# Building the slot table of a routed expert layer with one-hot matmuls instead of 64 indirect writes

**Trace summary.** One profiled execution on the slowest core, in us unless ns is written; L12 is line 12 of the kernel. 1 busy time (PEld: TensorE's weight loads), 2 busy tenths in 40 slices (PEclk: granted clock), 3 DMA queues, 4 the chain that ended last, 5 costly groups with the idle time before them and its releaser, 6 DMA issues.

```text
span 2460.0 us, 34908 instructions
## 1 busy us (share of the span) xinstructions
PE 2268.0 (92%) x10428; PEld 1733.6 (70%) x10428; DVE 1764.7 (72%) x1956; ACT 1339.8 (54%) x1718; POOL 994.4 (40%) x614
## 2 busy tenths in 40 slices
PE   2899999788899998999499999999999999999997
PEld 2687777544466665774278788888888888888886
DVE  7314666688532334474589999999999999999997
ACT  4213534588510112220167777777777777787875
POOL 1000000277410000115646655665666655555554
PEclk9899999899999999989799999999999999999999
DMA  7021011000223334122367777798887544543343
GB/s 276 18 69 35 26 44 52 14 1 1 93 79 106 103 94 159 52 95 104 116 253 230 245 219 218 237 319 299 268 250 237 177 124 131 190 123 89 97 148 111
DMA packets 138797, 338.18 MB, mean 137 GB/s; under 512 B 30257, under 2 KB 77361, under 8 KB 115953
## 3 DMA queue, kind: packets, MB, share of 16 engines
q1 hardware_dynamic: 99872, 269.82, 30.6%
q0 software_dynamic: 38864, 67.55, 12.4%
HBM read 542.04 MB, written 77.79 MB: 252 GB/s over the span
## 4 chain that ended last, share of the span: by engine, by line
PE 72%; DVE 8%; issue 6%; ACT 6%; POOL 4%; DMA 4%; SPq 0%; DVEq 0%; POOLq 0%; ACTq 0%
PE ps L645 67%; PE ps L856 4%; ACT tmp L931 3%; POOL slot_table L1883 3%; DMA gate_up<-in_w_e_up 2%; DMA region<-in_w_ada 1%; ACT region L931 1%; PE ps L874 1%; DVE tmp L1282 1%; DVE gate_up_parts L1744 1%; DVE rows_low L1738 1%; DVE gate_parts L1532 1%; DMA region<-in_w_out 0%; DVE down_low L1725 0%; POOL keep_low L1843 0%
## 5 line engine op out<-in xcount | busy, mean ns | idle before, releaser
L645 PE MATMUL ps<-gate_up_parts,rows_high 128*128 128x512 f32 x2032 | 643.6, 398 | 15.0 <-DVE rows_low L1738 15.0
L1744 DVE TENSOR_TENSOR gate_up_parts<-gate_up,gate_up_parts 128x2048 fp32r<-128x2048 f32 x256 | 576.9, 2294 | 3.8 <-ACT gate_up_parts L1158 3.8
L1158 ACT CAST gate_up_parts<-gate_up 128x2048 fp32r<-128x2048 f32 x256 | 476.2, 1911 | 47.2 <-DMA out_rows<-region 39.0
L645 PEld LDWEIGHTS ps<-gate_up_parts,rows_high 128*128 128x128 f32 x2032 | 375.7, 190 | 91.3 <-issue 13.7
L645 PE MATMUL ps<-gate_up_parts,rows_low 128*128 128x512 f32 x1016 | 400.5, 394 | 0.0
L645 PE MATMUL ps<-region 128*128 128x512 f32 (+10 forms) x1392 | 354.6, 467 | 33.0 <-ACT region L931 14.6
L1907 POOL DMA_INDIRECT out_rows<-region,tmp x127 | 277.6, 2185 | 201.2 <-issue 84.5
L1918 POOL TENSOR_TENSOR down_low<-region,down_high 128x1024 fp32r<-128x1024 f32 x127 | 308.2, 2427 | 7.1 <-issue 3.1
L645 PEld LDWEIGHTS ps<-region 128*128 128x128 f32 (+3 forms) x1392 | 149.2, 169 | 206.1 <-issue 153.6
L1896 POOL DMA_INDIRECT region<-h_rows,tmp x128 | 137.3, 1072 | 304.9 <-PE ps L856 258.0
L1173 ACT CAST down_high<-region 128x1024 fp32r<-128x1024 f32 x254 | 253.3, 1047 | 1.0 <-DMA region<-in_w_e_down 1.0
(11 more groups left out here) (279 smaller groups left out, 3874.7 us busy)
## 6 DMA issues: line engine op xcount, KB each, us to landing
gate_up<-in_w_e_gate SPq DMA_DIRECT2D x128, 1024.0 KB
gate_up<-in_w_e_up SPq DMA_DIRECT2D x128, 1024.0 KB
region<-in_w_e_down SPq DMA_DIRECT2D x127, 1024.0 KB
region<-in_w_in SPq DMA_DIRECT2D x36, 512.0 KB, 4.2
region<-in_w_ada SPq DMA_DIRECT2D x64, 256.0 KB, 2.7
region<-in_w_ada SPq DMA_DIRECT2D x4, 2048.0 KB, 16.1
region<-in_x SPq DMA_DIRECT2D x16, 512.0 KB, 13.6
out_rows<-region SPq DMA_DIRECT2D x9, 512.0 KB, 2.6
```

The costliest lines, as they stand in the source:

```text
L645: return pe.matmul(o, l, r, start=start, stop=stop, skip_group_check=skip)
L1158: act.copy(gu_hi[b][:, :, ks, :], e_gu[b][:, :, ks, :]).then_inc(w_hi, 1)
L1744: dve.tensor_tensor(gu_lo[b][:, :, ks, :], e_gu[b][:, :, ks, :], gu_hi[b][:, :, ks, :].bitcast(F32), ALU.subtract).then_inc(w_lo, 1)
```

**Old kernel.**

- median of three runs: 2465.03 us
- profiled execution: 2461.97 us, span 2460.0 us
- TensorE busy: 2268.0 us (92%)
- VectorE, ScalarE, GpSimd busy: 1764.7, 1339.8, 994.4 us
- 64 indirect writes of the slot table: 1122.2 us (first start) to 1214.5 us (last start)
- granted clock, 1090 to 1110 us: 0.65
- granted clock, 1122 to 1164.5 us: 1.00
- granted clock, 1197 to 1225 us: 0.50

**Task.**

```python
scores = jax.nn.sigmoid(h @ w_router)
choice = scores + router_bias
...
_, idx = lax.top_k(jnp.where(expert_mask, choice, -jnp.inf), TOP_K)      # 8 of 64 experts
sel = jnp.take_along_axis(scores, idx, axis=1)
gates = sel / jnp.sum(sel, axis=1, keepdims=True) * ROUTED_SCALE
...
dest = pad_start[e_sorted] + rank
slot_tok = jnp.full((n_slots,), T, jnp.int32).at[dest].set(flat_tok[order])
slot_w = jnp.zeros((n_slots,), jnp.float32).at[dest].set(flat_w[order])
...
def expert_block(acc, inp):
    tok, w, e = inp
    rows = h_pad[tok]
    y = swiglu(rows, w_gate[e], w_up[e], w_down[e])
    return acc.at[tok].add((y * w[:, None])), None
...
ffn = swiglu(h2, w_s_gate[l], w_s_up[l], w_s_down[l]) + routed_experts(...)
```

**Patch.** The table in HBM, its padding, the 64 indirect writes and the load are gone. For each assignment column, a one-hot of its row is multiplied with a one-hot of its tile that carries the token (less 1024), the high part of the gate and its low part. 64 matmuls, in sixteen jobs `tb` of four, add all of it up in PSUM bank 7, which the ring doesn't use; VectorE then adds 1024 to the token, and the two gate parts to each other. VectorE makes the one-hots and the gates, ScalarE the products with the high part, GpSimd the products with the token and the low part, each with two buffers. Two `tb` jobs follow each of the seven later shared-expert jobs, and two follow the first pair of down jobs. The second tile's first weight load now waits for the last `tb` job, as its buffer holds the one-hots.

```diff
@@ the list of jobs
                 job("pos")
                 job("cnt")
                 job("eid")
+            else:
+                job("tb", 2 * n - 2)
+                job("tb", 2 * n - 1)
         for t in range(TT):
             for half in range(2):
                 job("sd", t, half)
+            if t == 0:
+                job("tb", 2 * TT - 2)
+                job("tb", 2 * TT - 1)
@@ SyncE: first weight loads
             for b in range(2):
+                if b:
+                    wait_filled(sp, "tb", 2 * TT - 1)
                 load_gate_up(b, b)
                 load_down(b, b)
@@ TensorE
+                elif kind == "tb":
+                    u = j[1]
+                    pe.wait_ge(hot_ready, u + 1)
+                    pe.wait_ge(hot_gate, u + 1)
+                    pe.wait_ge(hot_pool, u + 1)
+                    for q in range(4):
+                        last = mm(ps[7][:, 0:3 * P], hot_row[u % 2][:, q, :],
+                                  hot_val[u % 2][:, q, :, :].rearrange("p v i -> p (v i)"),
+                                  u == 0 and q == 0, u == 2 * TT - 1 and q == 3, True)
@@ ScalarE
+                elif kind == "tb":
+                    u = j[1]
+                    act.wait_ge(hot_ready, u + 1)
+                    act.wait_ge(gates_ready, 2 * (u // 2) + 2)
+                    for q in range(4):
+                        s = 4 * u + q
+                        ins = A(hot_val[u % 2][:, q, 1, :], hot_tile[u % 2][:, q, :], ACT.Identity,
+                                scale=gate_hi[:, s:s + 1].bitcast(F32))
+                    ins.then_inc(hot_gate, 1)
...
-            act.wait_ge(tab_in, 16)
+            act.wait_ge(tab_ready, 3)
             for b in range(2):
                 gather_index(b, b, False)
@@ VectorE
+            def gates_of_slots(t):
 
                 wide = [P, TOPK, NE]
-                for t in range(TT):
-                    mine = s8[:, TOPK * t:TOPK * t + TOPK]
-                    if t >= 2:
-                        dve.wait_ge(pay_ready, t - 1)
-                    step(V(eqb[:, t % 2], bc(r_sl[:, t:t + 1, :], wide), bc(mine.unsqueeze(2), wide), ALU.is_equal))
-                    step(V(eqb[:, t % 2], eqb[:, t % 2], bc(r_gate[:, t:t + 1, :], wide), ALU.mult))
-                    dve.tensor_reduce(pay[:, TOPK * t:TOPK * t + TOPK, 1], eqb[:, t % 2], AX, ALU.add
-                                      ).then_inc(pay_ready, 1)
+                at = slice(TOPK * t, TOPK * t + TOPK)
+                step(V(eqb[:, 0], bc(r_sl[:, t:t + 1, :], wide), bc(s8[:, at].unsqueeze(2), wide), ALU.is_equal))
+                step(V(eqb[:, 0], eqb[:, 0], bc(r_gate[:, t:t + 1, :], wide), ALU.mult))
+                step(dve.tensor_reduce(gate8[:, at], eqb[:, 0], AX, ALU.add))
+                dve.tensor_copy(gate_hi[:, at], gate8[:, at]).then_inc(gates_ready, 1)
+                dve.wait_ge(gates_ready, 2 * t + 1)
+                V(gate_lo[:, at], gate8[:, at], gate_hi[:, at].bitcast(F32), ALU.subtract).then_inc(gates_ready, 1)
+
+            def one_hots(u):
+
+                wide = [P, 4, P]
+                at = slice(4 * u, 4 * u + 4)
+                if u == 0:
+                    dve.wait_ge(iota_ready, 1)
+                if u >= 2:
+                    wait_filled(dve, "tb", u - 2)
+                iota = bc(iota_f.unsqueeze(1), wide)
+                V(hot_row[u % 2], iota, bc(row_f[:, at].unsqueeze(2), wide), ALU.is_equal)
+                V(hot_tile[u % 2], iota, bc(tile_f[:, at].unsqueeze(2), wide), ALU.is_equal).then_inc(hot_ready, 1)
+
+            def slot_table():
+
+                wait_filled(dve, "tb", 2 * TT - 1)
+                dve.tensor_scalar(tab[:, :, 0], ps[7][:, 0:P], float(T), None, ALU.add).then_inc(tab_ready, 1)
+                dve.tensor_copy(tab[:, :, 1], ps[7][:, P:2 * P]).then_inc(tab_ready, 1)
+                dve.wait_ge(tab_ready, 2)
+                V(tab[:, :, 1], tab[:, :, 1], ps[7][:, 2 * P:3 * P], ALU.add).then_inc(tab_ready, 1)
...
+                elif kind == "tb":
+                    u = j[1]
+                    if u % 2 == 0:
+                        gates_of_slots(u // 2)
+                    one_hots(u)
+                    if u == 2 * TT - 1:
+                        slot_table()
@@ GpSimd
-            pool.wait_ge(pad_out, 16)
-            for s in range(TT * TOPK):
-                if s % TOPK == 0:
-                    pool.wait_ge(pay_ready, s // TOPK + 1)
-                pool.indirect_dma_start(out=tab_d, out_offset=bass.IndirectOffsetOnAxis(ap=rowi[:, s:s + 1], axis=0),
-                                        in_=pay[:, s, :], in_offset=None).then_inc(scat_out, 16)
-            pool.wait_ge(scat_out, 16 * TT * TOPK)
-            pool.dma_start(tab, tab_d.rearrange("(p i) c -> p i c", p=P)).then_inc(tab_in, 16)
+            for u in range(2 * TT):
+                pool.wait_ge(hot_ready, u + 1)
+                pool.tensor_scalar(hot_val[u % 2][:, :, 0, :], hot_tile[u % 2], tokid[:, u // 2:u // 2 + 1], None,
+                                   ALU.mult)
+                pool.wait_ge(gates_ready, 2 * (u // 2) + 2)
+                for q in range(4):
+                    s = 4 * u + q
+                    ins = pool.tensor_scalar(hot_val[u % 2][:, q, 2, :], hot_tile[u % 2][:, q, :],
+                                             gate_lo[:, s:s + 1], None, ALU.mult)
+                ins.then_inc(hot_pool, 1)
```

More of the change, by code:

```diff
@@ L100, in build_program @@
         triangles = over("triangles", A_W + 2048, 2 * P)
+        gate_high = over("gate_high", A_HG + 9216 + 3 * NE, NE)
+        row_one_hot = [over(f"row_one_hot{r}", A_QK + 6144 + 512 * r, 512) for r in range(2)]
+        one_hot_values = [over(f"one_hot_values{r}", A_VI + 1536 * r, 1536) for r in range(2)]
         tokw_high = {"i": over("tok_w_high_i", A_HG, 4096), "v": over("tok_w_high_v", A_HG + 8192, 4096)}
@@ L206, in build_program @@
         r_gate = sqx[:, :].rearrange("p (t e) -> p t e", e=NE)
-        padtab = sqx[:, 0:2 * P].rearrange("p (i c) -> p i c", c=2)
         c_col, sc_col, g1_col = (sb(n, [P, KD]) for n in ("c_col", "sc_col", "g1_col"))
@@ L229, in build_program @@
         rsm = part(A_HG + 9216, 16, NE)
-        pay, rowi = part(A_HG + 9216 + 12 * NE, NE, 2), rsm[:, 14, :].bitcast(U32)
-        s8 = rsm[:, 11, :]
+        s8, row_f, tile_f, gate8, gate_lo = (rsm[:, i, :] for i in (11, 0, 1, 2, 4))
+        gate_hi = part(0, NE, of=gate_high)
+        iota_f = part(A_W + 3584, P)
+        hot_row = [part(0, 4, P, of=m) for m in row_one_hot]
+        hot_tile = [part(A_QK + 7168 + 512 * r, 4, P) for r in range(2)]
+        hot_val = [part(0, 4, 3, P, of=m) for m in one_hot_values]
         zrow = part(A_HG + 10240, D)
@@ L242, in build_program @@
         v_d = nc.dram_tensor("values", (T, SBW), F32, kind="Internal").ap()
-        tab_d = nc.dram_tensor("slot_table", (P * SLOT_TILES, 2), F32, kind="Internal").ap()
         filled = sem("bank_filled")
@@ L286, in build_program @@
         eidtab_ready = sem("eidtab_ready")
-        pay_ready, pad_out, scat_out, tab_in = sem("pay_ready"), sem("pad_out"), sem("scat_out"), sem("tab_in")
+        iota_ready, hot_ready, hot_gate, hot_pool = (sem(n) for n in (
+            "iota_ready", "one_hots_ready", "one_hot_gate_high", "one_hot_token_and_gate_low"))
+        gates_ready, tab_ready = sem("gates_of_slots"), sem("slot_table_ready")
         acc_half, acc_out, zero_ready = sem("acc_half"), sem("acc_out"), sem("zero_ready")
@@ L432, in emptier @@
                 return "A" if j[1] in ("gs", "gh") else "V"
-            if k in ("o", "z", "s"):
+            if k in ("o", "z", "s", "tb"):
                 return ""
@@ L1066, in _ @@
                             act.wait_ge(qk_ready, idx - 1)
-                        else:
-                            act.wait_ge(pad_out, 16)
                         act.wait_ge(o_sum, 2 * (HEADS_HG if which == "sk" and cc >= 2 else HEADS_HG - 1))
@@ L1436, in slots @@
                 fan([dve.max(out=s8[:, TOPK * t:TOPK * t + TOPK], in_=r_sl[:, t, :]) for t in range(TT)])
-                step(dve.tensor_copy(pay[:, :, 0].rearrange("p (t k) -> p t k", k=TOPK),
-                                     bc(tokid[:, :].unsqueeze(2), [P, TT, TOPK])))
                 si, lo = rsm[:, 9, :].bitcast(I32), rsm[:, 10, :].bitcast(I32)
                 step(dve.tensor_scalar(si, s8, -1.0, None, ALU.add))
-                step(dve.tensor_scalar(lo, si, P - 1, 7, ALU.bitwise_and, ALU.logical_shift_left))
+                step(dve.tensor_scalar(lo, si, P - 1, None, ALU.bitwise_and))
+                step(dve.tensor_copy(row_f, lo))
                 hi_bit = rsm[:, 15, :].bitcast(I32)
@@ L1448, in slots @@
                 step(V(si, si, hi_bit, ALU.bitwise_or))
-                step(V(rowi.bitcast(I32), lo, si, ALU.bitwise_or))
+                step(dve.tensor_copy(tile_f, si))
+            def gates_of_slots(t):
                 wide = [P, TOPK, NE]
-                for t in range(TT):
```

(29 more changed lines are left out.)

**Effect.** Run time went up by 3.5%.

The changed kernel takes 2551.26 us (median of four runs, 2546.48 to 2558.84) against 2464.82 us of the kernel before: a ratio of 1.035, 95% interval 1.0313 to 1.0386. It is slower, by 86.4 us, and beyond the range of the prediction (2500 to 2546).

A forecast was written before the change was run, and what follows sets the result against it. TensorE's in-order queue was taken as the bound: 61 us of stops plus 14 of lower clock less 12.7 for the table wait gives +62, so 2524 us was predicted, range 2500 to 2546.

The forecast's parts named there:

- the gain is bounded by ScalarE's wait of 12.7 us for the table: In TensorE's 31.82 us gap: removing ScalarE's wait for the slot table's load can win at most 12.7 us.
- the gather of the first rows move forward unchanged: After the last down job: stores, weight parts and gather all shift with TensorE's end, the first gather staying in the gap.
- every up-projection job is followed by a stop: After each up-projection job: VectorE empties the bank, then gates, one-hots and GpSimd's products follow; 9.6 us, four times.
- Behind the first down jobs: Slots 14 and 15 wait likewise behind the first pair of down jobs, for 10.3 us.
- the length of GpSimd's turn: Within each up-projection stop: GpSimd's products take about 1.75 us, twice, from 0.61 for 128x512 and four narrow ones, estimated.
- ScalarE costs about 4 us behind each gate job: After the three gate jobs: ScalarE's Silu and its eight products stand in the way, about 4 us each.
- the granted clock falls after each of the eight stops: On TensorE after each stop: a lower granted clock; eight restarts at about 1.7 us, 14 us more.
- 61 of stops: On TensorE's formerly unbroken stretch: 38.4 + 12 + 10.3 = 61 us, some 9 us of it the 64 matmuls.

**Why the prediction had the side right and the size wrong.**

**The main cause.** TensorE stands still ahead of the one-hot matmuls, since what they need (gates and one-hots on VectorE, then products on ScalarE and GpSimd) is begun only when the shared-expert job before them has ended. The changed kernel has 68.5 us of such idle time where the kernel before had 0.9 us in the whole stretch; 62.1 us of it ended with GpSimd's last product. With only the order changed, VectorE's gates and one-hots and ScalarE's products put ahead of the emptying of the job before them, and no work removed, the kernel went from 2551.3 to 2499.4 us, and its distance from the first up-projection job to the first expert matmul from 201.4 to 149.5 us: 51.9 of the 86.9 us that the change had added there. With 56 of GpSimd's 64 low-part products left out as well it fell by another 14.5 us, to 135.0 (2485.4 us). What then stays against the kernel before is 20.5 us: about 10 for the 64 matmuls, 8.6 of waiting for the first pair, 2.9 for the last, less 7.6 by which the way from the last down job to the first expert matmul is shorter; the 6.6 that remain go for the most part with a lower clock around the first stop (the job behind it took 9.23 us, at 0.76).

**That the gain is bounded by ScalarE's wait of 12.7 us for the table, and is small beside the new stops: right in kind.** That wait is gone. But the way from the last down job to the first expert matmul became only 7.5 us shorter (28.7 against 36.2). The prediction had let the gather of the first rows move forward unchanged, and this step failed too, by 5.2 us. Before, it started after the weight loads of the next tiles had passed; now it starts within them, and from its start to the transposes it took 9.7 us in place of 4.6. With the loads held back behind the gather it took 5.25 us. The DMA traffic before, while the loads pass and in the first 4 us from the gather's start (GB/s is the last number):

```profile
1212.00:1214.00 2.00, 0.00 (x0) 0.00 (x0) 0.00 (x0) 0.00 (x0) 1.70 (x2) 0.50 0.97 406
1220.00:1222.00 2.00, 0.00 (x0) 0.00 (x0) 0.00 (x0) 0.00 (x0) 1.33 (x2) 0.50 0.00 0
1222.00:1224.00 2.00, 0.00 (x0) 0.00 (x0) 0.00 (x0) 0.00 (x0) 0.73 (x1) 0.50 0.85 242
```

The Trainium skill (DMA: Bandwidth & Descriptors, section "Issuing engines are not separate DMA queues") says that DMAs from different engines run on the same 16 DMA engines and interleave; this case agrees: after the change DMA ran at 410 to 428 GB/s from 1314 to 1318 us, with the gather under way.

**That every up-projection job is followed by a stop: right in place, mis-sized.** I had 9.6 us for each such stop (its terms add up to 9.7); measured are 15.7 (from 1131.93, the end of the job, to 1147.66, the start of the next), 15.7, 15.7 and 14.7, in all 61.9 in place of 38.4. Behind the first down jobs it was 15.4 in place of 10.3. The term that failed is the length of GpSimd's turn. I had taken 1.75 us for one wide and four narrow products, from a cast of 128x512 that took 0.61. The wide product took 1.56 to 2.46 us and the four narrow ones 2.3 to 3.1, so that a turn was 3.9 to 5.1 us. Behind the first up-projection job GpSimd began 4.5 us after the end of the job (I had 5.0), and its two turns took 9.7 us in place of 3.5: that is the miss. By estimate, from turns of 3.9 us while VectorE stood idle, two turns alone would take 7.8 us; the other 1.9 came where VectorE worked beside them. A cast was a poor stand-in for a product with a scalar of each partition; the trace before also had two-input subtractions of 128x512 on GpSimd, at 1.27 to 1.44 us each. Leaving out 56 of the narrow products made such a stop 5.4 us shorter.

The Trainium skill (GPSIMD Engine Reference, section "4.1 Engine selection") puts one-input operations of GpSimd roughly at line rate and two-input ones at about half VectorE's speed. The trace agrees for the cast (0.61 us for 128x512), and not for this product: 1.56 us at best, against 0.69 for VectorE's comparison of the same 128x512. The measurement decides.

**That ScalarE costs about 4 us behind each gate job: right.** Measured 3.84 us, three times (1155.97 to 1159.81 is the first). With VectorE's and ScalarE's work both put ahead of the shared job, the 1.89 us of waiting for the first of the two one-hot jobs behind a gate job are gone.

**That the granted clock falls after each of the eight stops, for 14 us: right in kind, and over twice too large.** It was 0.76 from 1123 to 1158 us and 0.80 in the next two such stretches, where it had been 1.00. But in the jobs behind the short stops, those behind a gate job, it was 1.00 (third row):

```profile
1123.00:1158.00 35.00, 20.41 (x43) 9.65 (x42) 15.89 (x41) 4.47 (x15) 18.19 (x20) 0.76 0.23 90
1158.00:1192.00 34.00, 19.57 (x48) 9.91 (x48) 11.01 (x19) 4.89 (x17) 18.19 (x20) 0.80 0.00 1
1159.80:1167.00 7.20, 7.04 (x17) 2.86 (x16) 0.13 (x1) 0.00 (x0) 0.00 (x0) 1.00 0.01 2
```

The three jobs behind the long stops took 7.7 to 8.3 us, the three behind the short ones 7.03. All seven shared jobs took 53.7 us in place of 49.7, and the down jobs 30.2 in place of 27.7: 6.5 us more, where the prediction added 14. Ten of the sixteen one-hot jobs took 1.62 us instead of 0.94, which is 6.8 us, but these lie inside the stops that were counted for themselves.

**The sum.** Forecast: 61 of stops, 14 of clock, less 12.7, which is +62. Measured: 88.8 of stops (61.9, 11.5 and 15.4), 6.5 of longer jobs outside them, less 0.9 for a wait that only the kernel before had, less 7.5, which is +86.9 by the traces; the medians give 86.4. Of the miss of 24.9 us, 23.5 are the stops behind the up-projections, 5.1 the one behind the down jobs, 5.2 the gather; the clock gives 7.5 back, and the small terms 1.4.

**What to carry to other kernels.**

Work that is put between the jobs of an in-order list costs its latency, not its busy time, if it is begun only when the job ahead of it has ended: trace from the moment at which its last operand can be begun, on every engine in turn, and look at what stands ahead of it in that engine's own order. Giving an idle engine a share isn't free when another engine waits for the slowest share: GpSimd had been idle for 38.36 us, and 62.1 us of TensorE's idle time ended with it. Price an operation from a row of the same kind, and ask of a transfer that now starts earlier what else is on the DMA engines then.

**What the runs showed of the hardware that was not expected.**

GpSimd's product of a 128x512 block with a scalar of each partition took 1.56 us where its cast of 128x512 took 0.61, and four such products of 128x128 took 2.33 us at the least, so cutting the block in four cost about half as much again.

In the changed kernel the same wide product took 2.46 us in the five cases in which VectorE made the second pair of one-hots beside it, and 1.56 in the eleven in which VectorE stood still. The four narrow ones took 2.6 to 3.1 us beside VectorE's work and 2.34 with VectorE idle, as here, where its last operation had ended at 1149.20:

```profile
1152.26 2.34 POOL L1944 TENSOR_SCALAR one_hot_values<-region 128x128 fp32r<-128x128 f32 x4
```

VectorE after, in the time of the first wide product (1136.41 to 1138.87):

```profile
1136.83 0.68 DVE L1504 TENSOR_TENSOR region<-region 128x512 f32<-128x512 f32 x1
1137.43 1.09 DVE L1487 TENSOR_TENSOR region<-region 128x512 f32<-128x512 f32 x1
```

VectorE's own comparison at L1487 took 1.09 us there and 0.68 at 1132.57, with GpSimd idle. So both engines were slower when they worked side by side. The Trainium skill (SBUF — State Buffer, section "SBUF: two separate sides") tells of a port pair that VectorE, in operations with two SBUF inputs among others, and GpSimd share, and that one of them holds for a whole instruction while the other blocks. The loss of 0.90 us by the product, which began while VectorE was at work, agrees with that. The comparison's loss doesn't: it ran inside the product's time and ended at 1138.52, before the product did (1138.87), with 0.41 us lost, where a block for the whole instruction would have held it until then; here the measurement decides. No run here separates the port from another reason.
